# Convolved products of a second layer: turned tiles moved between two product halves, a weight split moved behind the evictions, a load gated on four tiles

## The chip, the cores and the metric

One NeuronCore of a Trainium2 chip runs the whole program. Time is device time in microseconds (us), from launch to the last output byte; the shown times are the median and the extremes of 3 runs. One further run was profiled; the rows below come from it.

Five engines work side by side and meet only at semaphores: TensorE (PE in the profile; its weight loads are PEld), VectorE (DVE), ScalarE (ACT), GpSimd (POOL) and SyncE (SP), which here issues the DMAs. Each engine runs its own instruction list strictly in order: an instruction that waits holds up all that stand behind it on that engine.

## The reference, cut to what matters

Two transformer-like blocks run one after the other on 512 tokens of width 1024. The first ends with a mixture of 32 experts. The second (`_layer`) begins with a norm of the result, projects it with `w_in_2`, and sends the first 1536 columns (q, k and v of the delta rule, four heads of 128 each) through a causal convolution of four taps and a silu:

```
xn = _rms(x, norm_gain).astype(x.dtype)
proj = jnp.einsum('bsd,dp->bsp', xn, w_in)
qkv_a = jax.nn.silu(_causal_dwconv(proj[..., :A_QKV1], conv_w)).astype(f32)
q_a = _l2n(qkv_a[..., :nqk].reshape(b, s, DN_HEADS, DN_DK))
...
z_a = proj[..., A_QKV1:A_Z1].astype(f32)
beta = jax.nn.sigmoid(proj[..., A_Z1:A_B1].astype(f32))
```

The change lies at this place alone: the load of the first block's result, its norm, and the three blocks of 512 columns that are convolved.

## The kernel before

**Products.** Every matrix product is done in three passes for accuracy: both operands are split into a high and a low part, and `passes` (L499, L500, L501) issues high times high and the two mixed products. A weight matrix comes in units of 512 rows by 512 columns (1 MB). For each unit there is a *split*: ACT copies the raw unit to `whi` (L1966), then DVE subtracts to get `wlo` (L1155). A split on ACT waits until the raw unit has landed and until PE is done with the unit that held the same one of the two split places, that is, with the unit two places earlier.

**The convolved blocks.** Call the blocks 0, 1 and 2 (`qa` in the code; 512 columns each). A block has two units, so its product has two halves: the first half (`kh` 0) sums over the first 512 inputs, the second half (`kh` 1) over the rest. `part` runs one half: four channel tiles c, four input tiles k for each, three passes for each of these, so 48 matmuls of 512 columns. The four results stay in four PSUM banks, and result c is complete when its twelve matmuls of the second half are done; each then has a signal of its own.

For each channel tile, ACT evicts the result to the buffer `UB` (a copy `scratch<-PS`), DVE does the convolution in four instructions (one of L1685, three of L1688) into `CV`, ACT takes the sigmoid (`scratch<-work`), and DVE multiplies (`silu`, L1673). `to_natural` then turns the four channel tiles of a block back: PE does 16 transposes (L496) into four further banks, and ACT evicts those (`work<-PS`).

**The order.** It is written out by hand for each engine. PE: product of a block, both halves, then the turned tiles of the block before. ACT: two splits, the turned tiles' evictions of the block before, then the four evictions of the block with the sigmoids between. DVE: two splits, then convolutions and silus. At the start of block b's turn on ACT and DVE, the two splits are those of unit 0 and unit 1 of the *next* block (two units of the eight were split earlier), so the unit that is split second has to wait for PE to finish block b's second half.

**PSUM banks.** There are eight. `Banks` hands them out in the order in which they were filled: a product takes the bank that was filled longest ago, and its first matmul waits until that bank's content has been evicted.

**Loads.** SP issues them in order in `sync`. It first waits for the last expert's rows, then loads the block's result `x2_dram` in four tiles of 512 KB to `x1` (L2656), and then goes on with the weight units (L2586), each of which waits until the raw place is free. ACT's norm squares tile i as soon as it has landed (L1967).

Of the kernel before, what the change touches and what calls it, by code (L numbers as in the profile page):

```python
# [105 lines left out]
def build(nc, x, norm1_g, w_in, v_norm_g, w_s, b_s, q_norm_g, k_norm_g, lambda_q1, lambda_k1,  # L106
# [8 lines left out]
    NT = SEQ // P  # L115
    KD = D // P
    HB = 4
# [33 lines left out]
    hthi = sb("hthi", [P, KD, SEQ], F32R)  # L151
    htlo = sb("htlo", [P, KD, SEQ], F32R)
# [18 lines left out]
    def as_f32(ap):  # L171
        return ap.bitcast(F32)
# [183 lines left out]
    def raw_place(j):  # L356
        s = raw_slot[j]
        return raw[:, s, :] if s < NR else T[:, BANK + UNIT * (s - NR):BANK + UNIT * (s - NR + 1)]

    def split_place(j):  # L360
        s = split_slot[j]
        if s < NS:
            return whi[:, s, :], wlo[:, s, :]
        if s == NS + 2:
            return tuple(a[:, HB:2 * HB, :].rearrange("p k n -> p (k n)") for a in (yhi, ylo))
        at = slice(HB * (s - NS), HB * (s - NS) + HB)
        return tuple(a[:, at, :].rearrange("p k n -> p (k n)") for a in (hthi, htlo))


    pe, ve, ac, po = (Signal(sem(f"{n}_done")) for n in ("tensor", "vector", "scalar", "pool"))  # L370
# [9 lines left out]
    x2_tile = [landing(f"x2_tile{i}") for i in range(NT)]  # L380
# [6 lines left out]
    def inside(*key):  # L387

        return PS[:, bank.of[key] if not pe.counting else 0, :]
# [95 lines left out]
    def tensor(e):  # L485
        on = Waits(e)

        def fresh(*key):

            bank.take(key)  # L490
            on.wait_ge(*emptied(bank.before[key]))
            return PS[:, bank.of[key], :]

        def turn(o, i):
            n = i.shape[0]
            return e.transpose(o, i, ident[0:n, 0:n])  # L496
# [40 lines left out]
        def part(name, b, kh, turned, hi, lo, ready=None, by_k=None):  # L537

            j0, n = unit[name, b]
            j, last = j0 + kh, kh == n - 1  # L540
            wh, wl = halves(j)
            for c in range(HB):
                cols, key = slice(c * P, c * P + P), (name, b, c)
                if kh == 0:
                    bank.take(key)
                ps = PS[:, bank.of[key], :]
                for k in range(HB):
                    kk = kh * HB + k
                    on.wait_ge(*ve["lo", j])
                    if ready:  # L550
                        on.wait_ge(*ready)
                    if kh == 0 and k == 0:
                        on.wait_ge(*emptied(bank.before[key]))
                    if by_k:
                        on.wait_ge(*by_k(kk))
                    if turned:
                        m = passes(ps, wh[:, k, cols], wl[:, k, cols], hi[:, kk, :], lo[:, kk, :],
                                   kk == 0, kk == n * HB - 1)
                    else:
                        m = passes(ps, hi[:, kk, cols], lo[:, kk, cols], wh[:, k, :], wl[:, k, :],  # L560
                                   kk == 0, kk == n * HB - 1)
                    if k == HB - 1 and last:
                        m.then_inc(*pe.mark(*key))
                        bank.filled(key)
                        if c == HB - 1:
                            pe.also("unit", j)
                    elif k == HB - 1 and c == HB - 1:
                        m.then_inc(*pe.mark("unit", j))
                    yield

        def product(name, b, turned, hi, lo, ready=None, by_k=None, first=0):
            for kh in range(first, unit[name, b][1]):
                for _ in part(name, b, kh, turned, hi, lo, ready, by_k):
                    pass
# [299 lines left out]
        def to_natural(blk):  # L874
            for c in range(HB):
                ch = blk * HB + c
                ps = fresh("natural", ch)
                on.wait_ge(*ve["silu", ch])
                for i in range(NT):
                    m = turn(ps[:, i * P:i * P + P], CV[:, c, i * P:i * P + P])  # L880
                m.then_inc(*pe.mark("natural", ch))
                bank.filled(("natural", ch))

        for blk in range(3):
            product("qa", blk, True, hthi, htlo, by_k=lambda k: ve["out", "n3", k])
            if blk:
                to_natural(blk - 1)
        ps = fresh("ba")
        on.wait_ge(*ve["ba split"])
        for k in range(KD):  # L890
# [245 lines left out]
    def vector(e):  # L1136
        on = Waits(e)
# [4 lines left out]
        def settle():  # L1142

            on.wait_ge(*ve.now())
# [4 lines left out]
        def split():  # L1149

            j = next_unit[0]
            next_unit[0] += 1
            hi, lo = split_place(j)
            on.wait_ge(*ac["hi", j])
            tt(lo, raw_place(j), as_f32(hi), SUB).then_inc(*ve.mark("lo", j))  # L1155
# [514 lines left out]
        def silu(ch):  # L1670
            on.wait_ge(*ac["conv sigmoid", ch])
            a = CV[:, ch % HB, :]
            tt(a, a, SGB[:, ch % 2, :], MUL).then_inc(*ve.mark("silu", ch))  # L1673

        for blk in range(3):
            split()
            split()
            left = []
            for c in range(HB):
                ch, u = blk * HB + c, c % 2  # L1680
                a = CV[:, c, :]
                on.wait_ge(*ac["out", "qa", blk, c])
                if blk:
                    on.wait_ge(*pe["natural", ch - HB])
                ts(a, UB[:, u, LEAD:LEAD + SEQ], cw[:, ch, LEAD:LEAD + 1], None, MUL).then_inc(*ve.mark())  # L1685
                for k in range(LEAD):
                    settle()
                    stt(a, UB[:, u, k:k + SEQ], cw[:, ch, k:k + 1], a, MUL, ADD).then_inc(*ve.mark())  # L1688
                ve.also("conv", ch)
                left.append(ch)  # L1690
                while len(left) > (c < HB - 1):
                    silu(left.pop(0))

# [23 lines left out]
        for n in range(2):  # L1717
            part, tag = NAT[:, :, n * NH:(n + 1) * NH], f"len{n}"
# [204 lines left out]
        for b in range(2):  # L1923
            split()
            for c in range(HB):
                k = b * HB + c
# [20 lines left out]
    def scalar(e):  # L1947
        on = Waits(e)
# [12 lines left out]
        def act(o, i, f, bias=0.0, scale=1.0, accum_out=None):  # L1961
            need = {ACT.Exp: LOGS, ACT.Ln: LOGS, ACT.Sigmoid: "sigmoid_and_others"}.get(f)
            if need:
                use(need)
            if accum_out is None:
                return e.activation(o, i, f, bias=bias, scale=scale)  # L1966
            return e.activation(o, i, f, bias=bias, scale=scale, accum_out=accum_out)  # L1967

        def split():

            j = next_unit[0]
            next_unit[0] += 1
            hi, _ = split_place(j)
            on.wait_ge(*raw_got[raw_slot[j]][j])
            if split_prior[j] is not None:
                on.wait_ge(*pe["unit", split_prior[j]])
            if split_slot[j] >= NS and split_prior[j] is None:
                on.wait_ge(*pe["info"])
            act(hi, raw_place(j), ACT.Copy).then_inc(*ac.mark("hi", j))
# [294 lines left out]
        def to_natural(blk):  # L2274
            for c in range(HB):
                ch = blk * HB + c
                on.wait_ge(*pe["natural", ch])
                act(NAT[:, :, ch * P:ch * P + P], tiles(inside("natural", ch)), ACT.Copy).then_inc(
                    *ac.mark("out", "natural", ch))
# [6 lines left out]

        for blk in range(3):
            split()
            split()
            if blk:  # L2290
                to_natural(blk - 1)
            left = []
            for c in range(HB):
                ch, u = blk * HB + c, c % 2
                on.wait_ge(*pe["qa", blk, c])
                on.wait_ge(*(ve["conv", ch - 2] if ch > 1 else ve["lead"]))
                act(UB[:, u, LEAD:LEAD + SEQ], inside("qa", blk, c), ACT.Copy).then_inc(
                    *ac.mark("out", "qa", blk, c))
                left.append(ch)
                while len(left) > (c < HB - 1):  # L2300
                    silu(left.pop(0))
        on.wait_ge(*pe["ba"])
# [270 lines left out]
    def sync(e):  # L2573
        on = Waits(e)
# [62 lines left out]
        with e.If(v):  # L2637
# [4 lines left out]
            for j in range(EXTRA):  # L2642
# [3 lines left out]
                for dst, src in ((w13[:, 0], w1), (w13[:, 1], w3), (wdn, w2)):  # L2646
                    k = dst.shape[1]
# [6 lines left out]
        on.wait_ge(*x1_put["all"])  # L2654
        for i in range(NT):
            e.dma_start(x1[:, i, :], x2_dram[i * P:i * P + P, :]).then_inc(*x2_tile[i].mark(i))  # L2656
        for j in range(TWO + NR + 1, UNITS):
            load(j)
        on.wait_ge(*pe["yb2", 3])
# [64 lines left out]
```

## Time and profile before

| | |
|---|---|
| median of 3 runs | 1660.1 us (1658.23 to 1660.65) |
| the profiled run | 1657.57 us, span of its instructions 1655.8 us |
| PE busy | 1498.7 us, 91% of the span |
| DVE, ACT busy | 935.1 us (56%), 728.2 us (44%) |
| mean granted clock of PE | 0.946 of full speed |

In the timeline, a row gives the start and the length in us, engine, line of the kernel, the operation, output and inputs with shapes, the count, and in brackets the idle time before it and what ended that. PE rows of one matmul overlap with the next: what counts there is the distance between starts. `tensor_done` and the like in an order listing are the semaphores that an instruction waits for.

### The profile page before, as it was taken

Reading aid. Unit: us, or ns where it says so; the run is one execution under the profiler, and the core shown is the slowest. Engines: PE = TensorE matmul, PEld = TensorE weight load, DVE = VectorE, ACT = ScalarE, POOL = GpSimd, SP = SyncE. Lnnn points to the kernel's source line nnn. Section 1 sums busy time; section 2 is a strip of 40 time slices with the busy share of each in tenths; the row PEclk is TensorE's granted clock in tenths of the full one; section 3 lists DMA queues with packets and bytes.
Section 4 is the critical chain, followed back from the end, with each engine's and each line's share of the span. In section 5 each row is a group of like instructions: output and inputs, shape, how many; then the busy total and the mean of one; then the engine's idle time right before and its main releaser. Section 6 shows DMA issues by size and latency. Waiting matters only on the chain.

```text
span 1655.8 us, 19160 instructions
## 1 busy us (share of the span) xinstructions
PE 1498.7 (91%) x7927; PEld 1201.7 (73%) x7927; DVE 935.1 (56%) x1292; ACT 728.2 (44%) x1046; POOL 126.3 (8%) x87
## 2 busy tenths in 40 slices
PE   6999989899999855999999959896978999999998
PEld 5888866677668634888888848684957876778887
DVE  3544138754765456999999936755554453322343
ACT  4333234553454203787778743342222126642231
POOL 0000000000000001434433210000000000000000
PEclk9999999999999966999999979997978978999999
DMA  6232321122223525999999842101010013003331
GB/s 218 77 102 77 102 76 52 51 77 77 76 77 105 191 115 193 331 339 349 348 346 347 305 137 66 62 26 51 1 51 1 1 51 102 1 1 102 102 127 51
DMA packets 67746, 205.51 MB, mean 124 GB/s; under 512 B 9683, under 2 KB 10821, under 8 KB 55366
## 3 DMA queue, kind: packets, MB, share of 16 engines
q1 hardware_dynamic: 61762, 193.69, 33.1%
q0 software_dynamic: 5760, 10.50, 2.6%
q8 instruction: 64, 1.05, 0.3%
q14 instruction: 28, 0.23, 0.0%
q10 hardware_dynamic: 132, 0.03, 0.0%
HBM read 195.81 MB, written 16.78 MB: 128 GB/s over the span
## 4 chain that ended last, share of the span: by engine, by line
PE 81%; DVE 11%; ACT 5%; DMA 2%; issue 1%; SPq 0%; DVEq 0%; POOLq 0%; ACTq 0%
PE PS L499 20%; PE PS L501 19%; PE PS L500 19%; PE PS L496 5%; PE PS L931 5%; PE PS L1080 2%; DVE wlo L1155 2%; PE PS L1071 2%; ACT work L1966 2%; ACT whi L1966 1%; PE PS L1096 1%; PE PS L995 1%; PE PS L994 1%; PE PS L674 1%; DVE smalls L1147 1%
## 5 line engine op out<-in xcount | busy, mean ns | idle before, releaser
L1155 DVE TENSOR_TENSOR wlo<-raw,whi 128x2048 fp32r<-128x2048 f32 x74 | 169.5, 2291 | 328.9 <-ACT whi L1966 328.8
L1966 ACT ACTIVATE whi<-raw 128x2048 fp32r<-128x2048 f32 x74 | 141.5, 1912 | 302.8 <-PE PS L501 292.7
L499 PE MATMUL PS<-whi,hthi 128*128 128x512 f32 x480 | 198.7, 414 | 8.6 <-ACT work L1966 6.4
L499 PE MATMUL PS<-hthi,whi 128*128 128x512 f32 x480 | 196.9, 410 | 10.0 <-DVE work L1280 6.4
L501 PE MATMUL PS<-whi,htlo 128*128 128x512 f32 x480 | 189.9, 396 | 0.0
L500 PE MATMUL PS<-wlo,hthi 128*128 128x512 f32 x480 | 189.6, 395 | 0.0
L501 PE MATMUL PS<-hthi,wlo 128*128 128x512 f32 x480 | 188.5, 393 | 0.0
L500 PE MATMUL PS<-htlo,whi 128*128 128x512 f32 x480 | 188.0, 392 | 0.0
L1966 ACT ACTIVATE work<-PS 128x512 f32<-128x512 f32 (+3 forms) x204 | 105.5, 531 | 123.2 <-PE PS L995 53.0
L496 PE MATMUL PS<-consts,work 128*128 128x128 f32 (+1 forms) x652 | 100.5, 295 | 62.8 <-DVE work L1182 33.2
L496 PEld LDWEIGHTS PS<-consts,work 128*128 128x128 f32 (+1 forms) x652 | 83.4, 180 | 95.2 <-DVE work L1182 34.4
L1966 ACT ACTIVATE scratch<-PS 128x512 f32<-128x512 f32 (+4 forms) x117 | 58.2, 507 | 144.2 <-PE PS L496 69.2
L499 PEld LDWEIGHTS PS<-hthi,whi 128*128 128x128 f32 x480 | 90.8, 189 | 42.2 <-issue 13.8
L499 PEld LDWEIGHTS PS<-whi,hthi 128*128 128x128 f32 x480 | 92.2, 192 | 28.9 <-DVE wlo L1155 6.8
L501 PEld LDWEIGHTS PS<-whi,htlo 128*128 128x128 f32 x480 | 91.5, 191 | 19.6
L501 PEld LDWEIGHTS PS<-hthi,wlo 128*128 128x128 f32 x480 | 90.7, 189 | 19.6
L500 PEld LDWEIGHTS PS<-wlo,hthi 128*128 128x128 f32 x480 | 92.2, 192 | 17.0 <-issue 1.0
L500 PEld LDWEIGHTS PS<-htlo,whi 128*128 128x128 f32 x480 | 91.1, 190 | 15.6
L1155 DVE TENSOR_TENSOR htlo<-raw,hthi 128x2048 fp32r<-128x2048 f32 x38 | 86.8, 2287 | 8.4 <-ACT hthi L1966 7.6
L1155 DVE TENSOR_TENSOR wlo<-scratch,whi 128x2048 fp32r<-128x2048 f32 x37 | 84.6, 2286 | 8.1 <-ACT whi L1966 7.3
L2529 POOL DMA_INDIRECT work<-xn_scratch,slot_tokens x32 | 68.5, 2140 | 165.9 <-DVE scratch L1556 155.4
L499 PE MATMUL PS<-whi,yhi 128*64 128x256 f32 (+1 forms) x260 | 79.9, 307 | 0.9 <-DVE ylo L1582 0.9
(318 smaller groups left out, 2858.4 us busy)
## 6 DMA issues: line engine op xcount, KB each, us to landing
raw<-in_w SPq DMA_DIRECT2D x59, 1024.0 KB
raw<-in_w_in SPq DMA_DIRECT2D x44, 1024.0 KB
scratch<-in_w SPq DMA_DIRECT2D x37, 1024.0 KB
raw<-in_w_gate SPq DMA_DIRECT2D x8, 1024.0 KB
raw<-in_w_out SPq DMA_DIRECT2D x8, 1024.0 KB
raw<-in_w_up_a SPq DMA_DIRECT2D x6, 1024.0 KB
raw<-in_w_up_b SPq DMA_DIRECT2D x6, 1024.0 KB
merged<-in_x SPq DMA_DIRECT2D x4, 512.0 KB, 5.2
```

Source lines behind the costliest of these rows:

```text
L496: return e.transpose(o, i, ident[0:n, 0:n])
L499: e.matmul(o, lh, rh, start=start, stop=False)
L500: e.matmul(o, lh, rl, start=False, stop=False)
L501: return e.matmul(o, ll, rh, start=False, stop=stop)
L674: m = e.matmul(ps[:, i * P:i * P + P], AT[:, n % 2, k * P:k * P + P], vN[:, k, h * P:h * P + P], start=k == 0, stop=k == i)
L931: m = e.matmul(ps[:, h, :], l[:, h, :], r[:, h, :], start=True, stop=True)
L994: e.matmul(ps[:, h, :], qdT[:, h, :], S[:, h, :], start=True, stop=False)
L1071: e.matmul(ps[:, 0:widths[j]], kS[R, h // 2, j * P:j * P + P], qS[R, h // 2, j * P:SEQ], start=True, stop=True, skip_group_check=True).the ...
L1080: m = e.matmul(ps[:, (j2 - j) * P:widths[j]], tri if j2 == j else nones, SP_[:, u, offs[j2]:offs[j2] + widths[j2]], start=False, stop=j2 = ...
L1155: tt(lo, raw_place(j), as_f32(hi), SUB).then_inc(*ve.mark("lo", j))
L1966: return e.activation(o, i, f, bias=bias, scale=scale)
L2529: e.indirect_dma_start(out=XG[:, u, :], out_offset=None, in_=xn_dram, in_offset=bass.IndirectOffsetOnAxis(ap=idx[:, n:n + 1], axis=0), bou ...
```

## The change

Three edits. On PE, the turned tiles of block b-1 now stand between the two halves of block b, and no longer behind them. On ACT and DVE, of the two splits at the start of a block's turn the second one now stands behind the last eviction (ACT) or behind the last convolution (DVE) of the block. On SP, the weight loads that follow the four tiles of `x2_dram` now wait until the last of these has landed.

```
         for blk in range(3):
-            product("qa", blk, True, hthi, htlo, by_k=lambda k: ve["out", "n3", k])
-            if blk:
-                to_natural(blk - 1)
+            for kh in range(2):
+                if kh and blk:
+                    to_natural(blk - 1)
+                for _ in part("qa", blk, kh, True, hthi, htlo, by_k=lambda k: ve["out", "n3", k]):
+                    pass
```

```
@@ vector @@
         for blk in range(3):
             split()
-            split()
             left = []
...
                 left.append(ch)
+                if c == HB - 1:
+                    split()
                 while len(left) > (c < HB - 1):
                     silu(left.pop(0))
@@ scalar @@
         for blk in range(3):
             split()
-            split()
             if blk:
                 to_natural(blk - 1)
...
                 left.append(ch)
+                if c == HB - 1:
+                    split()
                 while len(left) > (c < HB - 1):
                     silu(left.pop(0))
@@ sync @@
         for i in range(NT):
             e.dma_start(x1[:, i, :], x2_dram[i * P:i * P + P, :]).then_inc(*x2_tile[i].mark(i))
+        on.wait_ge(*x2_tile[NT - 1][NT - 1])
         for j in range(TWO + NR + 1, UNITS):
             load(j)
```

ACT before, from the norm's eviction through block 0 to the splits at the start of block 1 (`whi<-raw` is a split, `scratch<-PS` an eviction, `scratch<-work` a sigmoid):

```order
L1966 ACTIVATE whi<-raw 128x2048 [waits tensor_done,raw2_landed]
L1966 ACTIVATE whi<-raw 128x2048 [waits tensor_done,raw0_landed]
L1966 ACTIVATE scratch<-PS 128x512 [waits vector_done]
L1966 ACTIVATE scratch<-PS 128x512
L1959 ACT_TABLE_LOAD [waits vector_done]
L1966 ACTIVATE scratch<-work 128x512
L1966 ACTIVATE scratch<-PS 128x512
L1966 ACTIVATE scratch<-work 128x512 [waits vector_done]
L1966 ACTIVATE scratch<-PS 128x512
L1966 ACTIVATE scratch<-work 128x512 [waits vector_done] x2
L1966 ACTIVATE whi<-raw 128x2048 [waits tensor_done,raw1_landed]
L1966 ACTIVATE whi<-raw 128x2048 [waits tensor_done,raw2_landed]
```

ACT of the change, at the same place:

```order
L1969 ACTIVATE whi<-raw 128x2048 [waits tensor_done,raw2_landed]
L1969 ACTIVATE scratch<-PS 128x512 [waits vector_done,tensor_done]
L1969 ACTIVATE scratch<-PS 128x512 [waits tensor_done]
L1962 ACT_TABLE_LOAD [waits vector_done]
L1969 ACTIVATE scratch<-work 128x512
L1969 ACTIVATE scratch<-PS 128x512 [waits tensor_done]
L1969 ACTIVATE scratch<-work 128x512 [waits vector_done]
L1969 ACTIVATE scratch<-PS 128x512 [waits tensor_done]
L1969 ACTIVATE whi<-raw 128x2048 [waits raw0_landed]
L1969 ACTIVATE scratch<-work 128x512 [waits vector_done] x2
L1969 ACTIVATE whi<-raw 128x2048 [waits tensor_done,raw1_landed]
L1969 ACTIVATE work<-PS 128x4x128 [waits tensor_done] x4
```

The split that waits for PE's whole block no longer stands ahead of the evictions; each eviction now has a wait of its own on PE (`tensor_done`), and the split behind the last eviction needs no further one.

PE before, at the end of block 1: the last four of the 16 turned tiles, and then block 2:

```order
L496 MATMUL PS<-consts,work 128x128 [waits vector_done,scalar_done]
L496 MATMUL PS<-consts,work 128x128 x3
L499 MATMUL PS<-hthi,whi 128x512 [waits scalar_done,vector_done]
L500 MATMUL PS<-htlo,whi 128x512
L501 MATMUL PS<-hthi,wlo 128x512
```

PE of the change, behind the same turned tiles, where the second half of block 1 follows:

```order
L496 MATMUL PS<-consts,work 128x128 [waits vector_done,scalar_done]
L496 MATMUL PS<-consts,work 128x128 x3
L499 MATMUL PS<-hthi,whi 128x512
L500 MATMUL PS<-htlo,whi 128x512
L501 MATMUL PS<-hthi,wlo 128x512
```

The product behind the turned tiles no longer waits for ACT (a bank's eviction) there, since the second half goes on in the banks that the first half took.

DVE of the change, at the end of block 0 and the start of block 1 (L1686 and L1689 the convolution, L1675 the silu, L1157 the split):

```order
L1675 TENSOR_TENSOR work<-work,scratch 128x512 [waits scalar_done]
L1686 TENSOR_SCALAR work<-scratch,consts 128x512 [waits scalar_done]
L1689 SCALAR_TENSOR_TENSOR work<-scratch,consts,work 128x512 [waits vector_done] x3
L1157 TENSOR_TENSOR wlo<-raw,whi 128x2048 [waits scalar_done]
L1675 TENSOR_TENSOR work<-work,scratch 128x512 [waits scalar_done] x2
L1157 TENSOR_TENSOR wlo<-raw,whi 128x2048 [waits scalar_done]
L1686 TENSOR_SCALAR work<-scratch,consts 128x512 [waits tensor_done,scalar_done]
```

Before, the two splits stood together behind the two silus; now one of them stands ahead of the last two silus.

## Rows read from the trace of the kernel before

**Rows 1.** The page's chain that ended last, share of the span by engine:
```profile
PE 81%; DVE 11%; ACT 5%; DMA 2%; issue 1%; SPq 0%; DVEq 0%; POOLq 0%; ACTq 0%
```

**Rows 2.** PE's waits, 985 to 1125 us: total us, times, longest:
```profile
PE PS L499 <- ACT scratch L1966: 5.6, 2, 2.8
```

**Rows 3.** Timeline of PE: blocks 1 and 2, then turned tiles of block 2:
```profile
1010.06 0.39 PE L499 MATMUL PS<-hthi,whi 128*128 128x512 f32 x1
...
1031.83 1.91 PE L496 MATMUL PS<-consts,work 128*128 128x128 f32 x16
1036.58 0.76 PE L499 MATMUL PS<-hthi,whi 128*128 128x512 f32 x1 [2.84 <-ACT scratch L1966]
...
1059.90 1.91 PE L496 MATMUL PS<-consts,work 128*128 128x128 f32 x16
1064.56 0.40 PE L499 MATMUL PS<-hthi,wba_r 128*8 128x512 f32 x1 [2.75 <-ACT scratch L1966]
...
1093.07 1.97 PE L496 MATMUL PS<-consts,work 128*128 128x128 f32 x16
1094.79 0.48 PE L499 MATMUL PS<-hthi,whi 128*128 128x512 f32 x1
```

**Rows 4.** Timeline of ACT, blocks 0 and 1:
```profile
1010.32 1.92 ACT L1966 ACTIVATE whi<-raw 128x2048 fp32r<-128x2048 f32 x1 [8.96 <-PE PS L501]
1012.14 1.06 ACT L1966 ACTIVATE scratch<-PS 128x512 f32<-128x512 f32 x2
...
1027.39 1.90 ACT L1966 ACTIVATE whi<-raw 128x2048 fp32r<-128x2048 f32 x1
1032.09 1.91 ACT L1966 ACTIVATE whi<-raw 128x2048 fp32r<-128x2048 f32 x1 [2.80 <-PE PS L501]
1033.90 2.04 ACT L1966 ACTIVATE work<-PS 128x512 f32<-128x512 f32 x4
1035.81 1.12 ACT L1966 ACTIVATE scratch<-PS 128x512 f32<-128x512 f32 x2
```

**Rows 5.** Timeline of DVE, block 0: first split, first convolution, last two silus:
```profile
1001.42 2.29 DVE L1155 TENSOR_TENSOR wlo<-raw,whi 128x2048 fp32r<-128x2048 f32 x1
...
1014.48 0.48 DVE L1685 TENSOR_SCALAR work<-scratch,consts 128x512 f32<-128x512 f32 x1
...
1026.73 1.47 DVE L1673 TENSOR_TENSOR work<-work,scratch 128x512 f32<-128x512 f32 x2
```

**Rows 6.** Busy time by stretch: us, PE, PEld, DVE, ACT, POOL, PEclk, DMA:
```profile
1036.58:1039.27 2.69, 2.69 (x6) 2.11 (x7) 2.59 (x5) 0.35 (x1) 0.00 (x0) 0.50 0.64 164
...
1094.80:1097.50 2.70, 2.70 (x15) 2.24 (x13) 2.23 (x2) 0.43 (x1) 0.00 (x0) 1.00 0.00 0
```

**Rows 7.** Timeline, 964 to 988 us: the four tiles, the load, the squares:
```profile
970.42 1.77 SPq L2656 DMA_DIRECT2D merged<-x_scratch  x4
972.24 0.47 SPq L2586 DMA_DIRECT2D raw<-in_w_in  x1
973.65 1.06 ACT L1967 ACTIVATE work<-merged 128x1024 f32<-128x1024 f32 x1 [5.20 <-DMA merged<-x_scratch]
...
979.05 1.06 ACT L1967 ACTIVATE work<-merged 128x1024 f32<-128x1024 f32 x1
```

**Rows 8.** Chain that ended last: the fourth tile here:
```profile
971.76 7.26 DMA merged<-x_scratch
```

**Rows 9.** The same chain: the fourth tile of `x` at the kernel's start:
```profile
2.21 6.93 DMA merged<-in_x
```

**Rows 10.** Timeline of SP at the kernel's start: first three weight loads:
```profile
5.86 1.50 SPq L2586 DMA_DIRECT2D raw<-in_w_in  x3
```

**Rows 11.** Timeline behind the blocks: ACT's split, DVE's copy, PE's next wait:
```profile
1093.33 1.91 ACT L1966 ACTIVATE whi<-raw 128x2048 fp32r<-128x2048 f32 x1
...
1097.48 0.18 DVE L1707 COPY smalls<-PS 128x32 f32<-128x32 f32 x1
...
1129.35 1.11 PE L496 MATMUL PS<-consts,work 128*128 128x128 f32 x4 [7.98 <-DVE work L1754]
```

More of the change, by code:

```diff
@@ L1676, in vector @@
             split()
-            split()
             left = []
@@ L1690, in vector @@
                 left.append(ch)
+                if c == HB - 1:
+                    split()
                 while len(left) > (c < HB - 1):
@@ L2288, in scalar @@
             split()
-            split()
             if blk:
@@ L2299, in scalar @@
                 left.append(ch)
+                if c == HB - 1:
+                    split()
                 while len(left) > (c < HB - 1):
@@ L2656, in sync @@
             e.dma_start(x1[:, i, :], x2_dram[i * P:i * P + P, :]).then_inc(*x2_tile[i].mark(i))
+        on.wait_ge(*x2_tile[NT - 1][NT - 1])
         for j in range(TWO + NR + 1, UNITS):
```

## The prediction, made before the changed kernel ran

> **What bounds the kernel now.** I read the chain of waits first. 81% of it is PE [rows 1], so a microsecond counts where PE stands still or runs slowly, and one on ACT or DVE only where PE waits for it. Then PE's waits in the stretch that the change touches: two waits for ACT at a product's first matmul, 2.8 us each, 5.6 us together [rows 2]. The timeline of PE shows where: both stand behind 16 turned tiles, one ahead of block 2's product (1036.58), one ahead of the small product that follows block 2 (1064.56) [rows 3]. The timeline of ACT says why. When block 1's product ends, ACT first does the split that had to wait for that end (1032.09), then the four evictions of the turned tiles (1033.90), and only then, at 1035.81, the first eviction of block 1 [rows 4]. The next product takes block 1's banks, so PE waits for that eviction. The reader is to see that ACT is not overloaded; its work stands in an order that holds the evictions back.
>
> Behind the first of the two waits PE ran at half its clock for a moment: 0.50, that is 1.2 of 2.4 GHz, from 1036.58 to 1039.27, six matmuls in 2.69 us [rows 6].
>
> **The blocks, worked out.** A product of two halves takes 1031.83 - 1010.06 = 21.77 us, a half 10.88, a matmul 21.77 / 96 = 0.227. Sixteen turned tiles take 1094.79 - 1093.07 = 1.72 us, start to next start [rows 3]. From block 1's first matmul (1010.06) to the product behind block 2 (1064.56) are 54.50 us. The same work without a wait and at full clock is 2 x 21.77 + 2 x 1.72 = 46.98 us. So 7.52 us are there to win: two waits, and what the half clock cost.
>
> Does the change win them? Three things must be ready in time.
>
> Banks: block 1's second half goes on in the banks of its first half and waits for none. Block 2 now takes the banks of the turned tiles that were evicted some 8 us before. The turned tiles of block 1 take block 1's banks, 10.88 us after its end. Both stalls lose their cause.
>
> Splits: the second half of block 1 needs the split that now stands behind the evictions, and the turned tiles need the silus behind it. On ACT an eviction can now start when its own result is complete. Block 0's results complete every 2.72 us (12 matmuls) through its second half, the first at about 1002.1, where before all of them waited for the split of 1010.32 [rows 4]. DVE ends the first split at 1001.42 + 2.29 = 1003.7 and can then begin the first convolution, 10.8 us earlier than the 1014.48 of before. From there to the end of the fourth convolution it took 1026.73 - 1014.48 = 12.25 us [rows 5]; so it ends at 1016.0, the second split at 1018.3, the last two silus (1.47) at 1019.7. PE reaches the turned tiles at 1010.06 + 10.88 = 1020.9. It is in time by 1.2 us, and by a little more because the last two silus are read by the last tiles alone. This is the smallest margin of the change. The ACT half of the second split, 1.92 us, starts after the fourth eviction at about 1010.9 and is hidden under convolutions.
>
> Block 1: its second half begins at 1020.94 + 1.72 = 1022.66; first result at 1025.4, evicted at 1026.0; convolutions to 1038.3, split to 1040.6, silus to 1042.0. PE comes to the turned tiles at 1022.66 + 2 x 10.88 = 1044.4, so 2.4 us are to spare. Block 2's second split, for the gate product, has some 10 us. The first splits stay where they were, at the end of a first half (as that of 1027.39 could have been had ACT been free [rows 4]).
>
> What is late next is nothing on this way: PE runs through. The turn of 16 tiles stays on PE's path; it is moved and not hidden. Term: -7.5 us, between 0 (all is given back) and -7.5, and worse by the rivals below.
>
> **The gated load.** Before, SP issues the next weight unit at 972.24, right behind the four tiles issued from 970.42 [rows 7]; the fourth tile's transfer takes 7.26 us and ends the wait of the norm [rows 8]. The gate delays that weight unit to about 979. It was split on ACT at 1027.39 [rows 4] and will be wanted at about 1021, 42 us later; SP's further loads all wait for later splits. So the loss is nothing. For the gain the nearest row is the start of the kernel: there four tiles of the same size were followed by the first weight load only at 5.86 [rows 10], 3.65 us after the fourth's issue and not 0.48, and the fourth took 6.93 us [rows 9]. That is 0.33 us less. The other end: no square could start before the first tile, and four follow each other at 1.06 us at best, the fourth at 973.65 + 3 x 1.06 = 976.8 where it was 979.05 [rows 7]: 2.2 us. I take 0.3, from the nearer row; ends 0 and 2.2. All that follows waits for this norm, PE first.
>
> The Trainium skill speaks against a larger gain: in "DMA: Bandwidth & Descriptors", Queues, rings and completion order, each DMA engine consumes the descriptors of one queue in ring order, and all of SP's are in one queue. By that a load issued behind the tiles doesn't hold them up, the gate is worth 0, and the sum would be -7.5. The 0.33 us of the rows neither proves nor excludes it.
>
> **Sum.** -7.5 - 0.3 = -7.8 us. The profiled run took 1657.57 us and would take 1649.8. It stands 2.5 us under the median of the runs shown, 1660.1, within what these runs differ by; against the median the forecast is 1652.3 us.
>
> **Does it arrive at the end?** Behind the blocks comes a product that PE runs without a wait, then a stretch in which PE waits 8.0 us for DVE (1129.35). The chain of ACT and DVE that leads there starts with the split of 1093.33 and the copy of 1097.48 [rows 11], both behind the end of that product on PE. So it starts earlier by the same amount. No load there is due by the clock of the DMA; each is issued at a split that moves along.
>
> **Rivals.**
>
> *The turned tiles end up waiting (slower).* If the evictions don't run ahead, say because ACT or DVE is still held at the block's end, the convolutions start at about 1010.6 as soon as the fourth result is there. The third silu then comes 12.25 + 2.29 + 0.7 = 15.2 us after that, at 1025.9, where PE arrived at 1020.9 and stalls in the middle of the turned tiles, some 4.3 us, in both blocks: 8.6 against 7.5 won. With half clock behind each stall (as behind the first of the two of before, 1.33 us [rows 6]) it is slower by up to 1.1 + 2.7 = 3.8 us, 1663.6. For it: the margin of 1.2 us is small. Against: each result has its own signal, and ACT has nothing else to do then. It decides against the change from a convolution that is 1.2 + 7.5 / 2 = 5 us late in both blocks.
>
> *Half clock behind the turned tiles.* The turned tiles now stand twice between halves. If each turn is followed by a stretch at 0.50, six matmuls' worth, the cost is 2.69 - 6 x 0.227 = 1.33 us each [rows 6], 2.7 us for two: gain 5.1, 1655.0. For it: it happened at 1036.58. Against: there the wait of 2.84 us had come between, and behind the 16 tiles of 1093.07, with no wait, the clock stayed at 1.00 [rows 6]. The Trainium skill, "TensorE: Matmul & The Clock Gate", Part 4: PE-mode transpose, says that a transpose doesn't count as busy for the clock in the way a matmul does, which would make this rival's case; the last row named doesn't agree.
>
> *Given back later.* Something behind the blocks that doesn't move along (an engine's own chain, a load) absorbs the gain: 1660. For it: PE's wait of 8.0 us for DVE. Against: that chain begins behind PE.
>
> *The gate is worth its upper end.* 7.5 + 2.2 = 9.7: 1650.4. This lies within the forecast's own range.
>
> **How the numbers follow.** Forecast, with its last rival: 0.70. Half clock: 0.11. Given back: 0.10. Turned tiles wait: 0.07. A remaining 0.02 is spread. 0.2% are 3.3 us, about what can be told from no change. The forecast and the half clock both lie beyond it: faster 0.82. Given back and half the rest are the same: 0.11. Slower 0.07. The range goes from the upper end of the gate less a microsecond of the runs' own scatter, 1649, to 1657, past the half clock and into a partial return.
>
> **What would show it.** In the changed profile PE should have no wait for ACT in this stretch, and the distance from block 1's first matmul to the small product should be 47 us. The first `scratch<-PS` of block 0 should stand about 8 us ahead of block 0's last matmul. A PE wait for DVE's silu (`work`, L1675) ahead of turned tiles would mean that the margin was wrong; a clock of 0.50 behind them, the second rival. The fourth square should start 0 to 2.2 us earlier after the tiles' issue. PE's 8.0 us wait should keep its length: if it grows by the gain, the gain was given back.

## The result, and the profile after

The changed kernel takes 1650.57 us (median of 7 runs, 1647.24 to 1653.93); the kernel before takes 1659.36 in the runs beside it (7 runs, 1656.19 to 1660.77). The ratio is 0.9948, 95% interval 0.9933 to 0.9962: 8.6 us faster, between 6.3 and 11.1. The forecast was 7.8 us less than 1660.1, 1652.3.

PE's waits in the changed kernel, from 960 to 1125 us (total us, times, longest):

```profile
PE PS L496 <- DVE work L1184: 16.2, 1, 16.2
PE PS L496 <- DVE work L1757: 8.1, 1, 8.1
PE PS L499 <- DVE ylo L1584: 0.9, 1, 0.9
PE PS L499 <- DVE htlo L1194: 0.8, 1, 0.8
```

The line of [rows 2], 5.6 us of waiting for ACT in two waits, has no successor. The 8 us wait behind the stretch [rows 11] kept its length, 8.1, and from the small product to the matmul behind that wait it takes 1123.40 - 1058.52 = 64.88 us, before 1129.35 - 1064.56 = 64.79: nothing was given back there.

The timeline of PE in the changed kernel: block 0's first matmul, block 1's first, then both groups of turned tiles, each now between two halves, and the small product:

```profile
989.49 0.50 PE L499 MATMUL PS<-hthi,whi 128*128 128x512 f32 x1 [0.80 <-DVE htlo L1194]
...
1011.43 0.39 PE L499 MATMUL PS<-hthi,whi 128*128 128x512 f32 x1
...
1022.32 1.91 PE L496 MATMUL PS<-consts,work 128*128 128x128 f32 x16
1023.98 0.47 PE L499 MATMUL PS<-hthi,whi 128*128 128x512 f32 x1
...
1045.88 1.91 PE L496 MATMUL PS<-consts,work 128*128 128x128 f32 x16
1047.54 0.48 PE L499 MATMUL PS<-hthi,whi 128*128 128x512 f32 x1
...
1058.52 0.40 PE L499 MATMUL PS<-hthi,wba_r 128*8 128x512 f32 x1
```

No row but the first names a wait. From block 1's first matmul to the small product it is 1058.52 - 1011.43 = 47.09 us; [rows 3] give 54.50 before. Behind both groups of turned tiles PE keeps its full clock (columns: stretch, length, PE, PEld, DVE, ACT, POOL, PEclk, DMA), where [rows 6] have 0.50:

```profile
1047.54:1050.20 2.66, 2.66 (x15) 2.22 (x14) 2.12 (x1) 2.46 (x5) 0.00 (x0) 1.00 0.02 6
1023.98:1026.70 2.72, 2.72 (x15) 2.25 (x14) 2.17 (x1) 2.46 (x5) 0.00 (x0) 1.00 0.04 11
```

ACT in block 0 of the changed kernel: the evictions stand apart, three of the four right when PE has completed the result (the third, left out here, stands behind the first sigmoid), and the second split behind the fourth:

```profile
1003.47 0.60 ACT L1969 ACTIVATE scratch<-PS 128x512 f32<-128x512 f32 x1 [0.74 <-PE PS L501]
1006.19 0.60 ACT L1969 ACTIVATE scratch<-PS 128x512 f32<-128x512 f32 x1 [2.12 <-PE PS L501]
...
1011.63 0.60 ACT L1969 ACTIVATE scratch<-PS 128x512 f32<-128x512 f32 x1 [0.38 <-PE PS L501]
1012.13 1.91 ACT L1969 ACTIVATE whi<-raw 128x2048 fp32r<-128x2048 f32 x1
```

The first eviction starts 8 us ahead of the next block's first matmul; in [rows 4] it was 2 us behind. DVE ends the split and the last two silus of block 0 so:

```profile
1017.22 2.29 DVE L1157 TENSOR_TENSOR wlo<-raw,whi 128x2048 fp32r<-128x2048 f32 x1
1019.42 1.29 DVE L1675 TENSOR_TENSOR work<-work,scratch 128x512 f32<-128x512 f32 x2
```

That is 1020.7, and PE reaches the turned tiles at 1022.3: 1.6 us to spare.

The gate: SP issues the four tiles at the same spacing as in [rows 7], and the weight unit 7.1 us after the first of them, where it was 1.8.

```profile
972.45 1.77 SPq L2660 DMA_DIRECT2D merged<-x_scratch  x4
979.55 0.39 SPq L2590 DMA_DIRECT2D raw<-in_w_in  x1
```

ACT's timeline in the changed kernel, the four squares on these tiles:

```profile
975.72 1.06 ACT L1970 ACTIVATE work<-merged 128x1024 f32<-128x1024 f32 x1 [4.92 <-DMA merged<-x_scratch]
977.02 1.06 ACT L1970 ACTIVATE work<-merged 128x1024 f32<-128x1024 f32 x1
978.31 1.06 ACT L1970 ACTIVATE work<-merged 128x1024 f32<-128x1024 f32 x1
979.56 1.06 ACT L1970 ACTIVATE work<-merged 128x1024 f32<-128x1024 f32 x1
```

The fourth starts 7.1 us after the first issue, where it was 8.6 in [rows 7]. But 0.85 us of these 1.5 are gone by the first product: from the first turned tile of the norm to block 0's first matmul it takes 989.49 - 982.82 = 6.67 us, before 988.13 - 982.31 = 5.82. Whether the 1.5 us are the gate's at all is what the experiments ask.

In the profiles the whole divides so (us, before and after): to the tiles' issue 970.42 and 972.45, where no instruction differs; from there to the fourth square 8.63 and 7.11; to block 0's first matmul 9.08 and 9.93; to the small product 76.43 and 69.03; to the end 591.24 and 592.68. The blocks alone give 7.40 us. The differences of 2 us ahead and 1.4 behind are in code that is the same. The stretch of the blocks itself hardly varies: 76.43 us here and 76.57 in the profile of the gate alone, which both have the old order, and 69.03 to 69.06 in the five profiles with both edits on the blocks and nothing added among them.

### The profile page after: what moved, and what is told of

Its sections match the earlier page's. It is cut to its first block, busy times and chain, and to the rows that moved or that the text cites. A ratio compares the mean times of both kernels' runs of the same rounds, so it can differ in the third digit from the quotient of the medians.

```text
span 1651.2 us, 19164 instructions
## 1 busy us (share of the span) xinstructions
PE 1499.6 (91%) x7927; PEld 1201.8 (73%) x7927; DVE 934.9 (57%) x1292; ACT 730.5 (44%) x1046; POOL 126.8 (8%) x87
## 4 chain that ended last, share of the span: by engine, by line
PE 77%; DVE 14%; ACT 6%; DMA 1%; issue 1%; SPq 0%; DVEq 0%; POOLq 0%; ACTq 0%
PE PS L499 19%; PE PS L501 19%; PE PS L500 18%; PE PS L496 5%; PE PS L933 4%; DVE wlo L1157 3%; PE PS L1082 2%; ACT whi L1969 2%; ACT work L1969 2%; PE PS L1073 1%; DVE smalls L1149 1%; PE PS L1098 1%; PE PS L997 1%; PE PS L996 1%; PE PS L674 1%
## 5 line engine op out<-in xcount | busy, mean ns | idle before, releaser
L1157 DVE TENSOR_TENSOR wlo<-raw,whi 128x2048 fp32r<-128x2048 f32 x74 | 169.6, 2291 | 323.3 <-ACT whi L1969 323.3
L1157 DVE TENSOR_TENSOR htlo<-raw,hthi 128x2048 fp32r<-128x2048 f32 x38 | 86.8, 2287 | 8.4 <-ACT hthi L1969 7.6
L1157 DVE TENSOR_TENSOR wlo<-scratch,whi 128x2048 fp32r<-128x2048 f32 x37 | 84.6, 2286 | 8.1 <-ACT whi L1969 7.3
```

## The experiments

Each time stands beside runs of the kernel before on the same chip: 1659.53 us for the first four experiments (23 runs), 1658.46 for the last four (21 runs).

**Gate alone.** The kernel before, with one line:

```
         for i in range(NT):
             e.dma_start(x1[:, i, :], x2_dram[i * P:i * P + P, :]).then_inc(*x2_tile[i].mark(i))
+        on.wait_ge(*x2_tile[NT - 1][NT - 1])
```

> The kernel before, with the gate alone: the weight loads wait for the fourth tile of the block's result. Theory (the load behind the tiles takes part of the DMA engines' time from them): the fourth square starts 7.1 us after the first tile's issue, as in the changed kernel, and not 8.6 as before; PE's wait for the norm shrinks by about 1.5 us. If the stretch of half clock behind that wait grows as it did in the changed kernel, 0.85 us of it are given back and the kernel gains 0.7 us, else 1.5. Rival (one queue is consumed in order, the load can't hold up the tiles): 8.6 us stay, gain 0.

Measured: 1661.96 us (12 runs), ratio 1.0013, 0.9999 to 1.0027: no gain, and by the interval at most 0.2 us of one. The squares in its timeline of ACT, with the tiles issued at 973.22:

```profile
976.40 1.06 ACT L1967 ACTIVATE work<-merged 128x1024 f32<-128x1024 f32 x1 [4.78 <-DMA merged<-x_scratch]
977.69 1.06 ACT L1967 ACTIVATE work<-merged 128x1024 f32<-128x1024 f32 x1
980.35 1.06 ACT L1967 ACTIVATE work<-merged 128x1024 f32<-128x1024 f32 x1 [1.51 <-DMA merged<-x_scratch]
981.54 1.06 ACT L1967 ACTIVATE work<-merged 128x1024 f32<-128x1024 f32 x1
```

The third tile is late as before although no load stands behind it, and the fourth square starts after 8.3 us. So the late tile is not, or not mainly, the load's doing. The theory's 7.1 didn't come; the rival's 8.6 is nearer.

**Blocks alone.** The changed kernel without that line:

```
-        on.wait_ge(*x2_tile[NT - 1][NT - 1])
```

> The change without the gate: turned tiles between the halves and second splits behind the evictions. Theory: from the first matmul of block 0 to the small product behind block 2 it takes 69.0 us as in the changed kernel (76.4 before), no wait of PE for ACT in the stretch, gain 7.4 us, and the whole change is this plus the gate. Rival (the two edits lean on each other, since the norm's end sets how late DVE's masks and first convolution are): with the norm 0.7 us later a wait for the silu appears and the gain is below 6.

Measured: 1649.10 us (6 runs), ratio 0.9946, 0.9927 to 0.9964, as large as the whole change. From block 0's first matmul to the small product, in its timeline of PE,

```profile
989.48 0.50 PE L499 MATMUL PS<-hthi,whi 128*128 128x512 f32 x1 [0.80 <-DVE htlo L1194]
...
1058.52 0.40 PE L499 MATMUL PS<-hthi,wba_r 128*8 128x512 f32 x1
```

it takes 69.04 us, and PE has no wait for ACT. The theory holds; the two edits together carry what was won.

**Turned tiles alone.** The kernel before with the edit on PE, the splits left where they were:

```
         for blk in range(3):
-            product("qa", blk, True, hthi, htlo, by_k=lambda k: ve["out", "n3", k])
-            if blk:
-                to_natural(blk - 1)
+            for kh in range(2):
+                if kh and blk:
+                    to_natural(blk - 1)
...
```

> The kernel before, with only PE's order changed: turned tiles between the two halves, both splits ahead of the evictions as before. Theory (the evictions then start only when a block has ended, since the second split waits for that end): the last silu of block 0 comes some 18 us after the block's end and PE, there after 10.9, stalls among the turned tiles by 6 us; the turned tiles are evicted behind the next block's end, so block 2 waits about 2.4 us for a bank, and both repeat. From the first matmul of block 0 to the small product about 83 us (76.4 before), the kernel 5 to 10 us slower than before. Rival (the turned tiles' place alone carries the gain, and the splits' is a detail): 3 to 7 us faster than before.

Measured: 1672.47 us (6 runs), ratio 1.0081, 1.0065 to 1.0097: 13 us slower, more than the 5 to 10 expected. Its PE waits from 960 to 1135 us:

```profile
PE PS L496 <- ACT scratch L1968: 6.3, 3, 2.7
PE PS L499 <- ACT work L1968: 5.2, 2, 2.6
```

The first line is the turned tiles that wait for the silu. The profile names ACT because the sigmoid of the next channel tile ends within 0.1 us of it: one group starts at 1030.48, where DVE's silu ended at 1030.33 and that sigmoid at 1030.40, and in the code it is the silu that the tiles wait for. The second line is the banks of the turned tiles, 2.6 us each, where about 2.4 were expected. From block 0's first matmul (994.43) to the small product (1079.98) it takes 85.55 us, 83 were expected. Waits of 11.7 us (these two lines, and 0.2 for DVE's silu by name) on top of 69.0 make 80.7; of the other 4.8 a part is PE's clock, 0.64 to 0.75 in stretches behind three of the waits (a figure between 0.50 and 1.00 is a mean over both levels):

```profile
1036.00:1038.00 2.00, 2.00 (x7) 1.61 (x6) 1.88 (x1) 0.00 (x0) 0.00 (x0) 0.64 0.00 0
...
1050.18:1053.00 2.82, 2.82 (x9) 2.20 (x10) 2.64 (x3) 2.30 (x5) 0.00 (x0) 0.66 0.03 2
1053.00:1056.00 3.00, 3.00 (x12) 2.42 (x11) 2.89 (x5) 1.10 (x2) 0.00 (x0) 0.75 0.94 303
```

By the clock that is missing, times the length, these three cost 2.4 us (an estimate). The slower rival of the prediction is real where evictions can't run ahead. But the stretch is only 85.55 - 76.43 = 9.1 us longer than before: the rest of the 13 lies outside it, in code that is the same, and stays open. In this profile the tiles' issue alone comes 5.0 us later than in [rows 7].

**Splits alone.** The kernel before with the edits on ACT and DVE, PE's order left as it was:

```
         for blk in range(3):
             split()
-            split()
...
+                if c == HB - 1:
+                    split()
```

> The kernel before, with only the second splits moved behind the evictions on ACT and DVE; PE's order is that of before. Theory: block 1's evictions still stand behind those of the turned tiles, which PE now does after block 1, so PE waits for a bank about 1.1 us (2.84 before); the convolutions of block 1 then run after its end, the split behind them ends about 15 us after it, and the second half of block 2 waits 3 to 4 us for that split. From the first matmul of block 0 to the small product about 75 us (76.4 before): 0 to 3 us faster. Rival (the splits' place carries the gain): the waits vanish, 5 to 7.5 us faster.

Measured: 1662.90 us (12 runs, 1652.81 to 1666.91), ratio 1.0006, 0.9987 to 1.0026: no gain that can be told. The waits came as expected, two of 1.4 us for banks and one for the split:

```profile
PE PS L499 <- DVE wlo L1155: 3.4, 1, 3.4
PE PS L499 <- ACT scratch L1967: 2.8, 2, 1.4
```

The stretch takes 1066.04 - 988.67 = 77.37 us, 2 more than expected; the clock behind the 3.4 us wait was 0.63 and then 0.74, which I hadn't counted:

```profile
1050.17:1052.90 2.73, 2.73 (x8) 2.17 (x9) 2.73 (x3) 0.21 (x1) 0.00 (x0) 0.63 0.60 143
1052.90:1055.60 2.70, 2.70 (x11) 2.18 (x10) 0.62 (x1) 0.00 (x0) 0.00 (x0) 0.74 0.97 292
```

Neither edit gains alone.

**PE kept busy.** The changed kernel, with matmuls that nothing reads:

```
+        ps = fresh("warm")
+        on.wait_ge(*x2_tile[0][0])
+        for _ in range(6):
+            m = e.matmul(ps, ident, C[:, 0:BANK], start=True, stop=True)
+        m.then_inc(*pe.mark("warm"))
+        bank.filled(("warm",))
         normalise_by_tile("n3")
```

> The changed kernel, with six extra matmuls of 128x512 on constants that PE runs into a free bank once the first tile has landed, while it would wait for the norm; nothing reads them. Theory (PE stands still for 16 us ahead of the norm's turned tiles, runs the first of them at 0.50, and how long it does so differs from profile to profile: 5.8 us from the first turned tile to the first product before, 6.7 in the changed kernel): with PE busy the clock stands at 1.00 when the turned tiles begin, their stretch takes 4.5 to 5.5 us, and the kernel is 1 to 2 us faster than the changed one, 1648.5 to 1649.5. Rival (the stretch is bound by DVE's and ACT's norm and evictions, not by PE's clock): same as the changed kernel, 1650.6. The extra matmuls cost time themselves if they end behind the norm.

Measured: 1651.76 us (12 runs, 1640.94 to 1655.82), ratio to the kernel before 0.9947, 0.9924 to 0.9971. The timeline of PE (the six matmuls are listed as 12):

```profile
978.45 7.82 PE L874 MATMUL PS<-consts 128*128 128x512 f32 x12 [8.98 <-DMA merged<-x_scratch]
986.74 3.71 PE L496 MATMUL PS<-consts,work 128*128 128x128 f32 x32 [0.47 <-DVE work L1190]
991.26 0.50 PE L499 MATMUL PS<-hthi,whi 128*128 128x512 f32 x1 [0.80 <-DVE htlo L1200]
```

From the first turned tile to the first product 4.52 us, where it was 5.82 and 6.67, and the clock stands at 1.00 (columns as above):

```profile
987.00:989.00 2.00, 2.00 (x21) 2.00 (x20) 1.01 (x2) 0.09 (x1) 0.00 (x0) 1.00 0.44 169
```

The local part of the theory holds: PE's clock sets that stretch. In the time of the whole it can't be seen. The forecast of 1648.5 to 1649.5 is not borne out, and the interval, 4.8 to 12.6 us faster than the kernel before, doesn't exclude it.

**PE kept busy, without the gate.**

The kernel of the last experiment without the line of the gate.

> The kernel above without the gate. Theory (the gate is worth little: in the profiles so far the fourth square started 7.1 and 8.3 us after the tiles' issue with it, and 7.9 to 8.6 without): same time as with the gate, within 1 us, and a fourth square at about 8.4 us. Rival (the gate is worth 1.5 us, and the gate alone showed less by chance): 1.5 us slower than with the gate.

Measured: 1649.82 us (10 runs), ratio 0.9944, 0.9925 to 0.9963, the same as with the gate. The fourth square started 976.21 - 967.76 = 8.45 us after the issue, the same stretch of turned tiles took 4.51. The gate is not missed. This and the blocks alone are no faster than the changed kernel by more than the intervals, so I found no version that beats it.

**Load first.** The changed kernel, the weight unit's load ahead of the tiles and no gate:

```
+        load(TWO + NR + 1)
         for i in range(NT):
             e.dma_start(x1[:, i, :], x2_dram[i * P:i * P + P, :]).then_inc(*x2_tile[i].mark(i))
-        on.wait_ge(*x2_tile[NT - 1][NT - 1])
-        for j in range(TWO + NR + 1, UNITS):
+        for j in range(TWO + NR + 2, UNITS):
```

> The changed kernel with the next weight unit's load issued ahead of the four tiles, and no gate: the load of 1 MB stands first in SP's queue. Theory (one queue is consumed in order, so what stands behind doesn't hurt and what stands ahead does): the tiles land later by the time of 1 MB at the rate the tiles show (about 400 GB/s), 2.6 us, the fourth square 10 to 11 us after the load's issue. Rival (the engines share their time between what is in the queue): the first tile is late by less than 1.3 us, and the fourth by about 1.3 as when the load follows the tiles.

One run, 1656.44 us, too few to compare times. SP's timeline, the load and then the tiles,

```profile
972.94 0.39 SPq L2590 DMA_DIRECT2D raw<-in_w_in  x1
973.37 2.10 SPq L2661 DMA_DIRECT2D merged<-x_scratch  x4
```

and ACT's timeline of the same run:

```profile
979.31 1.06 ACT L1970 ACTIVATE work<-merged 128x1024 f32<-128x1024 f32 x1 [8.81 <-DMA merged<-x_scratch]
```

The first square starts 5.94 us after the tiles' issue, where it took 3.2 to 3.3 in [rows 7] and the changed kernel: 2.7 us later, where the theory asked for 2.6 and the rival for less than 1.3. The fourth starts at 983.12, 10.2 us after the load's issue. A load ahead costs the tiles its whole time, in this one profile; that one behind costs little or nothing fits the same theory.

**Silu late.** The changed kernel, the second split's subtraction three times on DVE:

```
-        def split():
+        def split(times=1):
...
+            for _ in range(times - 1):
+                tt(lo, raw_place(j), as_f32(hi), SUB).then_inc(*ve.mark())
+                settle()
...
-                    split()
+                    split(3)
```

> The changed kernel, with the subtraction of each second split done three times on DVE (the two extra give the same values), so that the last two silus of each block come 4.4 us later. In the changed kernel the last two silus ended 1.55 us ahead of PE's arrival at the turned tiles in block 0 and 2.4 in block 1. Theory (that margin is all that stands between the change and the slower rival): PE waits for DVE's silu among the turned tiles, 1.5 to 2.5 us in block 0 and 0.3 to 1.5 in block 1, and from block 0's first matmul to the small product it takes 71 to 73 us (69.0). Rival (ACT's evictions or PE's own order set the pace, and DVE has slack that the timeline doesn't show): no such wait, 69.0.

One run, 1657.15 us, too few to compare times. PE waits among the turned tiles, once in each group:

```profile
1024.95 1.23 PE L496 MATMUL PS<-consts,work 128*128 128x128 f32 x8 [1.56 <-DVE work L1678]
1049.53 1.23 PE L496 MATMUL PS<-consts,work 128*128 128x128 f32 x8 [0.69 <-DVE work L1678]
```

DVE does the last two silus of block 0, in its timeline, so:

```profile
1024.12 1.28 DVE L1678 TENSOR_TENSOR work<-work,scratch 128x512 f32<-128x512 f32 x2
```

1.56 and 0.69 us, and 1061.51 - 989.52 = 71.99 us for the stretch, all within what was expected. The silus of block 0 end at 1025.40 and not at 1020.71, 4.7 us later, and PE waits 1.56 of these: so there are about 3 us of slack on DVE in block 0 and, by the same sum, 4 in block 1. It is more than the margin of the last silu, since the first eight tiles of a group don't need the last two silus. Beyond the slack PE waited.

## Why the prediction was right, point by point

*What bounds.* The two waits for ACT were the order's doing: with both edits they are gone, and the half clock behind the first with them. That the clock fell there is no rule for waits of this length. Behind the second, 2.75 us against 2.84, it stood at 1.00 in the kernel before:

```profile
1064.60:1067.30 2.70, 2.70 (x12) 1.03 (x13) 2.59 (x4) 0.40 (x1) 0.00 (x0) 1.00 0.00 0
```

The forecast took the 1.3 us of half clock as won because one profile showed them; in the profile of the gate alone the clock behind the first wait is 0.50 too (1039.50 to 1042.20) and the stretch as long, 76.57 us, so two profiles show them.

*The blocks.* 46.98 us were forecast for the work from block 1's first matmul to the small product, 47.09 were measured; 7.52 forecast to be won, 7.40 won. The three conditions came as worked out: the banks (no wait in the profile), the splits (in time), the silus with 1.6 us to spare in block 0 (1.2 forecast) and 2.5 in block 1 (2.4 forecast). The experiment with a late silu shows that this margin is real, and the two edits alone show that neither is a detail: the turned tiles between the halves need evictions that run ahead, and evictions that run ahead need the turned tiles out of their way on ACT.

*The gate.* 0.3 us were taken, with ends 0 and 2.2, and no run shows them. One profile of the change showed 1.5, which taken by itself would have made the term look too small. Over all profiles the fourth square started after 7.11, 8.32, 8.23 and 8.59 us with the gate (the change, gate alone, PE kept busy, silu late), and after 8.63, 7.93, 8.57, 8.61 and 8.45 without (before, and four experiments): means 8.06 and 8.44, a difference of 0.4 us inside a scatter of 0.6. The times lean the other way in all three pairs that differ by the gate alone: ratios to the kernel before of 1.0013 with it and 1 without, 0.9948 and 0.9946, 0.9947 and 0.9944. So the term is to be read as nothing that can be told; the total came out right without it. The upper end of 2.2 was too large as well: it let the squares follow each other at 1.06 us, their own length, where they start 1.25 to 1.30 us apart in the rows of the change. From the first square of before, 973.65, three such steps lead to 977.5 and not to 976.8, which leaves 1.6 us at most (an estimate).

The Trainium skill says, in "DMA: Bandwidth & Descriptors", Queues, rings and completion order, that each DMA engine consumes the descriptors of one queue in ring order. The load put first agrees with that: the first tile came 2.7 us later. Why the third tile is late in most profiles and not in that of the change stays open.

*The rivals.* Half clock behind the turned tiles: excluded, 1.00 behind both groups. The Trainium skill, "TensorE: Matmul & The Clock Gate", Part 4: PE-mode transpose, says that a transpose doesn't count as busy for the clock in the way a matmul does. This case doesn't agree: besides these two rows, the clock rose to 1.00 while the norm's turned tiles ran alone (last section). Given back later: not in the first 65 us behind the blocks (64.88 us and 64.79). From there to the end it takes 525.8 to 529.3 us in the four profiles that lack one or both of the edits on the blocks, and 522.6 to 529.1 in the six that have both, so nothing is seen there either, within that scatter. Turned tiles that wait: didn't occur in the change, and is what the turned tiles alone did, with 9.1 us in the stretch and not 3.8, because there the turned tiles' own evictions came late as well and the clock fell behind several waits. (By the prediction's own sum this rival would end at 1660.1 + 3.8 = 1663.9, not 1663.6.)

*The total.* 8.6 us measured and 7.8 forecast agree within the interval of 6.3 to 11.1. The blocks account for 7.4, and 7.4 lies in the interval by itself; the remaining 1.2 can't be assigned, and the runs don't ask for it.

## What to carry to other kernels

An in-order engine that must first do a job released late holds back everything behind it that was ready early: look in the timeline for a wait that ends at a block's end and stands ahead of work on that block's first results. Moving such a job and moving the consumer that fills the same gap can each be worth nothing or less alone, so work out the pair, with the time at which each input is ready on every engine. And a difference of one or two microseconds in one profile against one other is no evidence for an edit when the same stretch in unchanged code moves by as much.

## What the runs showed of the hardware that I had not expected

The tiles' issue came between 967.76 and 975.44 us in ten profiles although no instruction ahead of it that matters for it differs: the scatter of a kernel's time is made outside the changed stretch too, and a stretch that PE runs without a wait agrees between profiles within 0.1 us (69.03 to 69.06) where the totals of one kernel differ by several.

PE's clock rose from 0.50 to 1.00 while PE ran nothing but the norm's turned tiles, after 16 to 20 us of standing still, and at a different point in each of the eight profiles without extra matmuls. In the changed kernel (columns as above):

```profile
984.80:986.80 2.00, 2.00 (x11) 2.00 (x11) 0.00 (x0) 0.00 (x0) 0.00 (x0) 0.50 0.00 0
986.80:988.80 2.00, 1.89 (x15) 1.64 (x13) 0.12 (x1) 0.84 (x2) 0.00 (x0) 0.88 0.00 0
```

From the norm's first turned tile to the first product, this alone made 0.85 us between the two profiles compared first.
